# Rope rows per head, a product staged in PSUM, early square-root tables and shifted moving tiles in a fused MLA, convolution and SwiGLU layer on eight cores

**Trace summary.** How to read it: one execution, slowest core, us unless ns; L and a number is a source line. 1 busy time by engine, 2 the same in 40 slices (tenths; PEclk the granted TensorE clock), 3 DMA queues, 4 the chain that set the end, 5 groups by cost and what they waited for, 6 DMA issues and landing times.

```text
span 698.5 us, 10827 instructions; the slowest of 8 cores (680.3 to 698.5 us)
## 1 busy us (share of the span) xinstructions
PE 605.3 (87%) x4074; PEld 564.6 (81%) x4074; DVE 379.8 (54%) x680; ACT 359.3 (51%) x627; POOL 403.7 (58%) x282
## 2 busy tenths in 40 slices
PE   0558898989589998985999999697999999999994
PEld 0338897978477776775999999696999999999993
DVE  2668878845468787764799926955312221110003
ACT  3347758535355666867533445345444444434441
POOL 0013766400388855225867766556588989877771
PEclk9977999999699999997888888677799999999998
DMA  7982742002133323200849543189368675555611
GB/s 193 289 262 67 266 137 69 9 27 77 62 107 99 98 75 109 75 0 22 260 142 277 176 151 117 34 251 276 108 206 248 211 216 181 179 176 152 183 61 60
DMA packets 34404, 99.67 MB, mean 143 GB/s; under 512 B 3904, under 2 KB 4928, under 8 KB 33856
## 3 DMA queue, kind: packets, MB, share of 16 engines
q1 hardware_dynamic: 32432, 95.22, 44.4%
...
HBM read 97.33 MB, written 1.64 MB: 142 GB/s over the span
## 4 chain that ended last, share of the span: by engine, by line
PE 47%; DVE 4%; ACT 1%; issue 0%; DVEq 0%; ACTq 0%
PE ps L1381 46%; DVE ps L1570 2%; PE ps L1367 1%; DVE mix_over_hb L1566 0%; DVE mix_final_final L1632 0%; DVE mix_gate L1595 0%; DVE mix_nrm L1627 0%; DVE mix_nrm L1584 0%; DVE mix_h_h L1590 0%; PE ps L1392 0%; ACT L1356 0%; ACT L1331 0%; ACT mix_y L1318 0%; ACT kept_rest_wt L1278 0%; DVEq L1219 0%
## 5 line engine op out<-in xcount | busy, mean ns | idle before, releaser
L1262 POOL TENSOR_TENSOR kept_ring_wt<-kept_rest_raw,kept_ring_wt 128x1024 fp32r<-128x1024 f32 (+1 forms) x47 | 111.8, 2379 | 45.3 <-ACT kept_ring_wt L1278 45.3
L1381 PE MATMUL ps<-mix_h_h,kept_ring_wt 128*128 128x256 f32 x792 | 100.0, 288 | 5.7 <-DVE mix_h_h L1590 5.7
L1381 PEld LDWEIGHTS ps<-mix_h_h,kept_ring_wt 128*128 128x128 f32 x792 | 98.6, 197 | 6.5 <-issue 5.5
L1262 POOL TENSOR_TENSOR kept_ring_wt<-kept_ring_raw,kept_ring_wt 128x1024 fp32r<-128x1024 f32 (+1 forms) x32 | 76.5, 2391 | 26.1 <-ACT kept_ring_wt L1278 26.1
L1278 ACT ACTIVATE kept_ring_wt<-kept_rest_raw 128x1024 fp32r<-128x1024 f32 (+1 forms) x47 | 49.0, 1042 | 73.9 <-PE ps L1381 67.5
L250 POOL TENSOR_TENSOR latents_xs<-latents_xraw,latents_xs 128x1024 fp32r<-128x1024 f32 x16 | 38.5, 2406 | 76.4 <-ACT latents_xs L320 76.3
L1381 PE MATMUL ps<-kept_own_h,kept_ring_wt 128*128 128x256 f32 (+1 forms) x432 | 64.1, 317 | 2.3 <-PEq L731 2.3
L1381 PEld LDWEIGHTS ps<-kept_own_h,kept_ring_wt 128*128 128x128 f32 x432 | 63.5, 222 | 2.5 <-issue 2.5
L1612 DVE TENSOR_TENSOR ps<-ps,mix_over_act_out 128x256 f32<-128x256 f32 x22 | 9.5, 433 | 101.9 <-PE ps L1381 101.9
L434 PE MATMUL ps<-latents_wlat,latents_xs 128*128 128x288 f32 x384 | 59.8, 307 | 2.3 <-DVE latents_wlat L610 2.3
L1278 ACT ACTIVATE kept_ring_wt<-kept_ring_raw 128x1024 fp32r<-128x1024 f32 (+1 forms) x32 | 33.5, 1046 | 47.4 <-PE ps L1381 44.6
...
## 6 DMA issues: line engine op xcount, KB each, us to landing
...
```

Source lines behind the costliest of these rows:

```text
L1262: pool.tensor_tensor(wt[j % WT][:, 1, 0:tiles], raw[j % RAW][:, 0:tiles], wt[j % WT][:, 0, 0:tiles].bitcast(F32), ALU.subtract).then_inc(w ...
L1381: ins = pe.matmul(out_, wt[j % WT][:, s, f], moving(n, m), start=(first and n == 0 and s == m == 0), stop=(last and n == len(tiles) - 1 an ...
```

**Old kernel.**

| | us |
|---|---|
| median of 3 runs | 694.98 (694.85 to 705.94) |
| profiled execution | 700.29 |
| its span, core 0 (slowest) | 698.5 |
| its span, core 4 (slowest of die 1) | 689.1 |
| PE busy on core 0 | 605.3 (87%) |
| POOL, DVE, ACT busy on core 0 | 403.7, 379.8, 359.3 |

**Task.**

```python
h = rms_norm(x, g_mix) * (1 + sc1) + sh1
q_lat, kv_lat, k_rope, glu_in, gate_a, gate_b = jnp.split(h @ w_in, SPLIT_IDX, axis=-1)
q = (rms_norm(q_lat, g_q) @ w_uq)            # 8 heads of 64 + 32 (rope)
kv = rms_norm(kv_lat, g_kv) @ w_ukv          # 8 heads of 64 key + 64 value
attn = mla_attention(q_nope, rope(q_rope), k_nope, rope(k_rope), v)   # causal softmax
y_attn = attn @ w_o_attn
u = causal_depthwise_conv(glu_a * sigmoid(glu_b), w_dw, b_dw)         # 31 taps, 512 channels
y_conv = silu(layer_norm(u, g_cn, b_cn)) @ w_pw2
y = sigmoid(gate_a) * y_attn + sigmoid(gate_b) * y_conv
x = x + gt1 * (y @ w_out)
h = rms_norm(x, g_ffn) * (1 + sc2) + sh2
g, up = jnp.split(h @ w_gu, 2, axis=-1)
x = x + gt2 * ((silu(g) * up) @ w_down)      # hidden width 2816
return rms_norm(x, g_final)
```

**Modification.** Four edits that don't depend on each other.

1. The semaphore of the three rope copies becomes one for each key buffer; TensorE waits for buffer h just ahead of the first piece of heads 0, 1 and 2, instead of for all three ahead of the first piece of all.
2. y's gated product is written to `staged(m)` in PSUM instead of to `hb` in SBUF, and the addition that follows reads it there and writes back in place.
3. ahead of each of the three waits for a square root's sums, ScalarE takes the square root of one column, `k.eps`, into a new tile `k.spare`.
4. `h`, `xh`, `h2`, `hid` and `attn` are placed `MOVED` = 64 bytes later; the first and the last address are rounded to 128 bytes instead of 64.

```diff
+LINE = 128
+MOVED = 64
...
-        rows_loaded, rope_loaded = sem("rows_loaded"), sem("rope_loaded")
+        rows_loaded, rope_loaded = sem("rows_loaded"), [sem(f"rope_loaded{i}") for i in range(KBUFS)]
...
                 for i in range(KBUFS):
-                    sp.dma_start(key[NOPE:KROWS, i].bitcast(F32), k.kr_dram).then_inc(rope_loaded, 16)
+                    sp.dma_start(key[NOPE:KROWS, i].bitcast(F32), k.kr_dram).then_inc(rope_loaded[i], 16)
...
                 def scores(g):
                     h, s, place, _ = half_of(g)
+                    if g % 3 == 0 and h < KBUFS:
+                        pe.wait_ge(rope_loaded[h], 16)
...
                 pe.wait_ge(rows_loaded, 16)
-                pe.wait_ge(rope_loaded, 16 * KBUFS)
...
-    h2 = Places(nc, "mix_h2", k.h_at, k.qry_at)("h2", [P, DT, 2, TOK], F32R)
+    h2 = Places(nc, "mix_h2", k.h_at + MOVED, k.qry_at)("h2", [P, DT, 2, TOK], F32R)
...
-    hid = Places(nc, "mix_hid", early_at, sb.at)("hid", [P, HT, 2, TOK], F32R)
+    hid = Places(nc, "mix_hid", early_at + MOVED, sb.at)("hid", [P, HT, 2, TOK], F32R)
...
                     elif stage == "attn" and i == 0:
+                        act.activation(k.spare[:, 0:1], k.eps[:, :], ACT.Sqrt)
                         act.wait_ge(ln_summed, 2)
...
                         if i == DT - 1:
+                            act.activation(k.spare[:, 1:2], k.eps[:, :], ACT.Sqrt)
                             act.wait_ge(x1_sum, DT)
...
+                act.activation(k.spare[:, 2:3], k.eps[:, :], ACT.Sqrt)
                 act.wait_ge(x2_sum, DT)
...
-                        dve.tensor_tensor(hb[:, m % 2, 0:TOK], ps[:, bank_of("conv", m), 0:TOK], gate[:, 2 * m + 1, :],
+                        dve.tensor_tensor(staged(m), ps[:, bank_of("conv", m), 0:TOK], gate[:, 2 * m + 1, :],
                                           ALU.mult).then_inc(dve_taken, 1)
                     for m in pair:
                         dve.wait_ge(dve_taken, taken_by("conv", m))
-                        dve.tensor_tensor(staged(m), hb[:, m % 2, 0:TOK], gate[:, 2 * m, :], ALU.add).then_inc(y_sum, 1)
+                        dve.tensor_tensor(staged(m), staged(m), gate[:, 2 * m, :], ALU.add).then_inc(y_sum, 1)
...
-        base, end = -(-nc.sbuf_base // 64) * 64, nc.sbuf_usable_end // 64 * 64
+        base, end = -(-nc.sbuf_base // LINE) * LINE, nc.sbuf_usable_end // LINE * LINE
...
         k.eps, k.half_pi = sb("eps", [P, 1]), sb("half_pi", [P, 1])
+        k.spare = sb("spare", [P, 4])
...
-        k.attn = Places(nc, "kept_attn", k.prob_at, k.val_at)("attn", [P, CT, 2, TOK], F32R)
-        own = Places(nc, "kept_own", k.h_at, k.qry_at)
+        k.attn = Places(nc, "kept_attn", k.prob_at + MOVED, k.val_at)("attn", [P, CT, 2, TOK], F32R)
+        own = Places(nc, "kept_own", k.h_at + MOVED, k.qry_at)
```

**Predicted.** TensorE was taken as the bound, so only its stops and matmul time count. 9 + 9 + 7.4 - 0.5 = 24.9 us off the median 694.98 gave 670; 8-in-10 range 663 to 680.

**Outcome.** Run time went down by 3.1%.

The changed kernel takes 674.37 us, median of four executions, against 699.97 for the kernel before beside it. The ratio is 0.969, 95% interval 0.963 to 0.976.

The account below looks back on a forecast made before the run.

Parts of the forecast that it names:

- the moved tiles: `up`, `down`, `attn`: 1680 matmuls fall from 120.0 ns to between 113.5 and 117.9; 7.4 us gained (3.5 to 10.9).
- Rope rows: Start of attention: TensorE's 7.85 us stop before its first score goes; third maximum up to 10 us earlier; 9 taken (7 to 10).
- The cover of the first modulation sum: Attention: TensorE would want GpSimd's first sum at 211, finished by 206.29; 5 us of cover left, so the gain stays.
- The product in PSUM: Step forming y: additions at 0.43 us, y whole 7.4 us earlier, clock gives 2.6, supply takes up to 3; net 9 (6 to 10).
- The remainder of the term: After y, in `out`: 2.6 us from the higher clock, less up to 3 us where the weight supply lacks cover.
- TensorE waits for weights in `out`: Sign in `out`: if TensorE starts to wait for weights there, the prediction is wrong.
- The rule that was weighed against this step: Moved tiles: the skill's independent read ports mean an address can't matter, so this term is 0.
- The early square roots: Three square-root table loads: an added one-column instruction of 0.30 us on the path at two; net loss 0.5 us (0 to 0.7).
- The distance does nothing: Rival, chance 0.24: `up` and `down` stay at 120.0 ns, 17.5 us gained, time 677.5 (675 to 682).
- attention gives its gain back: Rival, chance 0.09: a later DMA or sum in attention is waited for; gain 1 instead of 9, time 678.
- the common 32 bytes: Rival, chance 0.03: operands off multiples of 64 slow all 3946 matmuls; 26 us lost, 17.5 gained, time 703.
- runs of 72 on `h2` in 8.3 us: Sign on the moved tiles: runs of 72 matmuls on `h2` take 8.3 us instead of 8.8.

Follow-up runs that it names:

- early modulation steps: Changed kernel with VectorE's modulation steps 0 to 3 around the layer norm's sums and `w_ada` pieces 4 to 7 asked for six jobs earlier: 673.22 us, ratio 0.962.
- cut instructions: Kernel before with GpSimd's low weight parts of the `out` jobs cut into four instructions each: 689.97 and 725.47 us; y whole after 17.2 us instead of 21.6.
- second profile: The changed kernel itself, unaltered, run a second time beside other kernels: 686.85 us, ratio 0.972 to the kernel before.

**Why the prediction was right, and where it was off.**

The direction, the order of size and the range held. Three of the four terms lie inside their bounds; that of the moved tiles lies just under its lower one and at less than half of what was put into the sum. Step by step, with the means of cores with the full clock:

**Rope rows: forecast 9 (7 to 10), measured 8.0.** The mechanism is as put: the first load is there before it is wanted, and TensorE no longer stops for all three. The first maximum moved by 7.8 us on the mean core; on core 4, from which 8.3 had been read, it moved by 8.3, but its stop was the longest of the cores with the full clock (7.85, the others 7.0 to 7.2). The clock gave 0.8 us more up to the third maximum on core 4 and 1.0 on the mean core, where up to 1.7 had been counted; whether it lasts to the end of attention can't be seen in the scatter of the second row. The cover of the first modulation sum held: TensorE uses it at 209.51, after 0.48 us of waiting for VectorE.

**The product in PSUM: forecast 9 (6 to 10), measured 7.2 in the changed kernel.** Additions at 0.38 to 0.43 us, no stop ahead of `out`, the clock at 1.00: all as forecast. y was to be whole 438.5 - 424.9 = 13.6 us after `conv`'s first matmul, and it took 13.7. The gain is 8.0 us instead of 7.4 because y before was whole at 446.5, when the last low part ended, and not at 445.97, when TensorE resumed. The remainder of the term, 2.6 us from the clock less the supply, was put at 1.6 and came to -0.8: from y's end to `up`'s second job it is 40.1 us and was 39.3. The prediction named the cause (loads behind a wait of SyncE, the same bytes in less time) and gave it up to 3 us; in the changed kernel it takes 3.4, all of the clock's gain and 0.8 more, and with the early modulation steps 2.4 of them come back. By the prediction's own list of signs, that TensorE waits for weights in `out` meant that it was wrong, and for this part it was: what it had not seen is that VectorE's first modulation step would run beside GpSimd and last 2.55 us, which holds SyncE until 427.75. With this edit alone the step took 0.74 us and the remainder came to +0.6. The clock falls to 0.50 ahead of `up` in both kernels, on core 4 over 452 to 465 us and over 476 to 485.8 before; what part of the 0.8 us comes from its longer stay was not separated.

That the additions waited for GpSimd's instruction is now shown by the cut instructions. The Trainium skill says in SBUF — State Buffer, Who interferes with whom, that a VectorE instruction with two SBUF inputs contends with one of GpSimd that reads SBUF, for the whole instruction. The runs agree: one of a pair took 2.6 us beside instructions of 2.4 to 2.6 us, one takes 0.80 to 0.97 beside instructions of 0.79, and 0.38 to 0.43 with one input in PSUM.

**The moved tiles: forecast 7.4 (3.5 to 10.9), measured 3.4.** This is the step that was off. At 117.8 ns the tiles are worth 1680 x 2.2 ns = 3.7 us, 3.5 of it in `up` and `down`, and that is what the stretches show; I had taken the middle between two rhythms (7.4; the bounds 3.5 and 10.9 give 7.2) because `z` and `y` showed both. The error was in reading their place: I noted that `z` lies 64 bytes off a grid of 128 and called the moved tiles "64 apart, like `z`". Modulo 256 `z` is at 192 and the moved tiles at 64, and at 64 only 1 of 40 cores found 113.3 ns in `up`. With 192 `up`'s part of the term comes on most cores, 117.0 us for the stretch instead of 121.7, and `down`'s does not, 66.9 instead of 67.1. What inside TensorE's reads makes 256 the period, and what decides the rhythm at the start of a row, stays open.

The rule that was weighed against this step, the independent read ports of TensorE: Matmul & The Clock Gate, Part 2, in the Trainium skill, would leave `up` at 123.8 us whatever the place. The runs differ from it: 123.8, 121.7 and 117.0 us for the same matmuls at three places.

**The early square roots: forecast -0.5 (0 to -0.7), measured about -0.1.** A spare instruction took 0.20 us, not 0.30. The last stretch is 0.1 us longer; ahead of `up` leaving it out changed nothing that could be seen. The gain at the first root (`ln_std`) is off the path, as put.

**The sum.** 24.9 us forecast; the stretches give 16.9, and 18.5 in the second profile; the three edits alone give 8.0 + 6.7 + 2.6 = 17.3. Within the scatter of the second row (about 2 us) they add up. Without that row they give 7.6 + 8.4 + 3.3 = 19.3 against 18.0 and 17.9, so some 1.4 us are lost when they stand together, and `out` has them: 23.2 us with the PSUM product alone, 24.6 and 24.3 in the changed kernel, where the modulation step holds the queue. The median fell by 20.6 all the same. The rest, some 2 to 4 us, is within the interval of the ratio (4.5 us either way); no stretch shows where it comes from. So the nearness of 674.4 to the forecast 670 is in part luck: by the stretches alone it would be 676.5 to 678.1, still in the range, but nearer to the 677.5 of the rival whose mechanism fell.

**The rivals.** "The distance does nothing" is refuted, "attention gives its gain back" too (the second row of the table), and the common 32 bytes cost nothing: `h` has 120.6 ns a matmul, 120.5 before. Of what I said would show it, "runs of 72 on `h2` in 8.3 us" failed (8.64).
